# A seventh down chunk of each feed-forward network by seven products instead of eight, its sums folded block by block

### Which function is being tuned?

```python
x = x + jnp.square(jax.nn.relu(h @ w_up)) @ w_down          # first block
return rms_norm(x, norm_final)
...
hid = jnp.square(jax.nn.relu(n2 @ w_up_2))                   # second block
mlp_out = hid @ w_down_2
h = h + rms_norm_2(mlp_out, norm_mlp_post)
```

### What does the change do?

Down 6 becomes the seventh chunk by seven products; down 7 stays plain. Seven things follow from it.

- The weights of down 6 go to the `w_down` space instead of the two raw buffers; POOL makes four more sums, and ACT and DVE split seven tiles instead of four, in up 7.
- The split of the last chunk (kind "whole": four ACT copies to `act_hi`, four POOL subtractions to `act_lo`) stands ahead of down 6 instead of inside it. The small "whole" for one block of `a_hi` goes.
- The seven products of down 6 use four bank pairs, (4,5), (6,7), (0,1), (2,3), (4,5), (6,7), (2,3), instead of two.
- The fold leaves up 7. Its steps stand in DVE's list among the emptyings of these products, as many as before: eight additions in the first network, seven in the second.
- The splits of down 7's four weight tiles stand between the emptyings of products 0 to 3.
- The constants of the second block ("load2") and, in the second network, the residual ("unpark") are fetched once product 0's banks are empty. The residual goes to `x_late`, which lies over the `w_down` space; apply and the stores use it there.
- `fold_made` and the waits on it go.

```diff
 def seven(g):
     name, row0 = GROUPS[g][:2]
-    return name in ("w_down", "w_down_2") and row0 < FF - 2 * T
+    return name in ("w_down", "w_down_2") and row0 < FF - T
...
+        if last:
+            sums, held = None, self.count("lo_a", 4)
+            self.add("whole", held=held, sq=squared)
...
         for j in range(7):
-            bank = 4 + 2 * (j % 2)
+            bank = (4, 6, 0, 2, 4, 6, 2)[j] if last else 4 + 2 * (j % 2)
...
-        s.add("whole", held=s.count("lo_a", 1), sq=s.count("sq", 0), dst="parts")
-        up(after="fold")
-        after_last()
-        steps = s.bank_steps("add", "tok", "parts", rows=4, halves=2, dst=dst)
-        go(steps, 1)
-        s.add("whole", held=s.count("lo_a", 4), sq=s.count("sq", 0), dst="act")
-        go(steps, 16)
-        s.add("unpark", ready=ready(), dst=dst)
+        up()
+        for st in s.products(dst, last=True):
+            taken = filled_by(st)
+            if st.n == 0:
+                after_last(taken)
+                s.add("unpark", ready=taken, dst=dst)
+            s.add("fold", n=st.n, ready=taken, dst=dst)
         last(s.bank_steps("add", "tok", "act", rows=4, halves=2, dst=dst, by_tile=True))
...
             def fold(st):
+                q, (x11, x12, x21, x22) = sums_of[st.dst], quarters(st.dst)
+                if st.n > 0:
+                    wait_ready(dve, st.ready, None)
+                if st.n == 1:
+                    dve.tensor_tensor(x11, x11, q["q1"], ALU.add)
+                elif st.n == 2:
+                    then(dve.tensor_tensor(q["q6"], q["q6"], q["q1"], ALU.add))
+                elif st.n == 3:
+                    then(dve.tensor_tensor(q["q1"], q["q6"], q["q5"], ALU.add))
+                elif st.n == 4:
+                    then(dve.tensor_tensor(q["q7"], q["q7"], q["q6"], ALU.add))
+                    if st.dst == "y":
+                        dve.tensor_tensor(x22, q["q7"], q["q5"], ALU.add)
+                    else:
+                        then(dve.tensor_tensor(q["q5"], q["q7"], q["q5"], ALU.add))
+                        dve.tensor_tensor(x22, x22, q["q5"], ALU.add)
+                elif st.n == 5:
+                    dve.tensor_tensor(x12, x12, q["q1"], ALU.add)
+                elif st.n == 6:
+                    then(dve.tensor_tensor(x21, x21, q["q7"], ALU.add))
...
                 elif k == "unpark" and st.dst == "y":
-                    pool.wait_ge(fold_made, 2)
-                    wait_ready(pool, st.ready[0:1], turn)
-                    pool.dma_start(x[:].rearrange("q t d -> q (t d)"), x_dram).then_inc(x_again, 16)
+                    wait_ready(pool, st.ready, turn)
+                    pool.dma_start(x_late[:].rearrange("q t d -> q (t d)"), x_dram).then_inc(x_again, 16)
```

More of the change, by code:

```diff
@@ L152, in __init__ @@
         self.yg, self.banks_of = yg, banks_of
+        self.last = last
         self.mean, self.sq_sum = mean, sq_sum
@@ L374, in ahead, with products @@
         return out
-    def products(self, dst, first=False):
+    def products(self, dst, first=False, last=False):
         g = self.group
@@ L387, in products @@
         squared = self.count("sq", 0)
-        sums = self.add("sums", counts={"sum_a": 4}, sq=squared, held=self.count("lo_a", 0)).sum_a
-        held = self.count("lo_a", 7)
+        if last:
+            sums, held = None, self.count("lo_a", 4)
+            self.add("whole", held=held, sq=squared)
+        else:
+            sums = self.add("sums", counts={"sum_a": 4}, sq=squared, held=self.count("lo_a", 0)).sum_a
+            held = self.count("lo_a", 7)
         for j in range(7):
-            bank = 4 + 2 * (j % 2)
+            bank = (4, 6, 0, 2, 4, 6, 2)[j] if last else 4 + 2 * (j % 2)
             banks = (bank, bank + 1)
@@ L398, in products @@
             ends.append((bank + 1, self.cell(self.fills[bank + 1] + 1, ("bank", bank + 1))))
-            yield self.add("product", banks, n=j, dst=dst, first=first, splits=splits,
+            yield self.add("product", banks, n=j, dst=dst, first=first, last=last, splits=splits,
                            units=[self.placed(self.mine[j])], held=held, of=ends, sum_a=sums, sq=squared)
-        self.last_bank = 5
+        self.last_bank = bank + 1
 def at(count, turn, plus=0):
@@ L549, in run_mlp, with up @@
     def run_mlp(dst, after_last, last):
-        def up(after=None):
-            s.gemm("up", "T", "act", pairs=True, dst=dst, after=after)
+        def up():
+            s.gemm("up", "T", "act", pairs=True, dst=dst)
         def down(first=False):
@@ L763, in make_schedule @@
     s.gemm("up", "T", "act", ready=act_ready, pairs=True)
-    run_mlp("x", lambda: s.add("load2", ready=all_out()), first_end)
+    run_mlp("x", lambda taken: s.add("load2", ready=taken), first_end)
     go(s.project0, 16)
@@ L1152, in part_lo, with quarters @@
             eng.tensor_tensor(a_lo[:, j], parts[j], a_hi[:, j], ALU.subtract).then_inc(lo_a, 1)
+        def quarters(dst):
+            rows_of = {"x": x, "y": y}[dst]
+            return [rows_of[:, 2 * rows:2 * rows + 2, 512 * cols_:512 * cols_ + 512] for rows in range(2) for cols_ in range(2)]
         def copies_of(st):
@@ L1226, in _ @@
                     sp.wait_ge(out_made, 2 * tt + half + 1)
[L1227 removed]
+                    sp.dma_start(out[P * tt:P * tt + P, cols_of], x_late[:, tt, cols_of]).then_inc(stored, 16)
             sp.wait_ge(stored, 16 * 2 * TT)
@@ L1716, in handle @@
                     split(st, turn)
+                    if st.last:
+                        return
                     act.wait_ge(sq_made, at(st.sq, turn))
@@ L1725, in handle @@
                     act.wait_ge(lo_a, at(st.held, turn))
[L1726 to L1730, removed]
+                    for c in range(4):
+                        act.activation(act_hi[:, c, :], sq[:, c, :], ACT.Copy).then_inc(hi_a, 1)
                 elif k == "split":
@@ L1967, in gemm @@
                     split(st, turn)
-                if st.after == "fold" and st.bank == 0:
-                    fold(st)
                 b = st.bank
@@ L2030, in handle @@
                     split(st, turn)
+                elif k == "fold":
+                    fold(st)
                 elif k == "product":
@@ L2400, in handle @@
                     block_sums(pool, st, turn)
-                elif k == "product":
+                elif k == "product" and not st.last:
                     for j in (st.n - 1, st.n) if st.n == 6 else (st.n - 1,):
@@ L2405, in handle @@
                 elif k == "whole":
-                    pool.wait_ge(hi_a, at(st.held, turn, 1))
-                    if st.dst == "parts":
-                        pool.tensor_tensor(a_lo[:, 2], sq[:, 0:2, low_], a_hi[:, 2], ALU.subtract).then_inc(lo_a, 1)
-                    else:
-                        for c in range(4):
-                            pool.wait_ge(hi_a, at(st.held, turn, c + 1))
-                            pool.tensor_tensor(act_lo[:, c, :], sq[:, c, :], act_hi[:, c, :], ALU.subtract).then_inc(lo_a, 1)
+                    for c in range(4):
+                        pool.wait_ge(hi_a, at(st.held, turn, c + 1))
+                        pool.tensor_tensor(act_lo[:, c, :], sq[:, c, :], act_hi[:, c, :], ALU.subtract).then_inc(lo_a, 1)
                 elif k == "gemm":
```

28 lines of the change are left out of this document (6 added, 22 removed).

### What did one profiled run look like?

The page is one execution under the profiler, slowest core; times in us unless marked ns, Lnnn a source line. Parts: engine busy times, 40 slices in busy tenths (PEclk is TensorE's granted clock), DMA queues, the critical chain, the costliest instruction groups (busy, mean ns, idle before and its releaser), DMA issues.

```text
span 1565.7 us, 21038 instructions
## 1 busy us (share of the span) xinstructions
PE 1549.0 (99%) x7752; PEld 1303.1 (83%) x7752; DVE 987.3 (63%) x1188; ACT 662.7 (42%) x1092; POOL 482.6 (31%) x282
## 2 busy tenths in 40 slices
PE   8999999999999999999999999999999999999998
PEld 6888888888788888888888898988888988888886
DVE  5454876435477776876664747357356677777765
ACT  5352665244444443443533433643334453434342
POOL 2451000000037776752300000020013047767732
PEclk9999999999999999999999999999999999999999
DMA  6422136221313233215332132243334332213133
GB/s 247 150 70 79 41 108 191 79 81 54 135 54 108 108 108 107 107 55 160 89 106 83 55 95 71 92 162 105 111 124 147 135 108 102 89 45 135 67 116 120
DMA packets 44997, 164.35 MB, mean 105 GB/s; under 512 B 5584, under 2 KB 5784, under 8 KB 44272
## 3 DMA queue, kind: packets, MB, share of 16 engines
q1 hardware_dynamic: 40608, 144.82, 28.4%
q0 software_dynamic: 4304, 18.38, 3.4%
HBM read 158.89 MB, written 5.85 MB: 105 GB/s over the span
## 4 chain that ended last, share of the span: by engine, by line
PE 93%; DVE 4%; ACT 2%; DMA 1%; issue 1%; SPq 0%; DVEq 0%; ACTq 0%
PE banks L1235 29%; PE banks L1237 29%; PE banks L1236 29%; PE banks L1534 1%; PE banks L1413 1%; DVE nmax L2230 1%; DVE w_lo L1944 1%; DMA w_raw<-in_weights 1%; PE banks L1352 0%; PE banks L1596 0%; DVE banks L2229 0%; PE banks L1572 0%; PE banks L1564 0%; PE banks L1523 0%; DMA x_tok<-in_x 0%
## 5 line engine op out<-in xcount | busy, mean ns | idle before, releaser
L1235 PE MATMUL banks<-act_hi,w_hi 128*128 128x512 f32 (+1 forms) x1088 | 413.7, 380 | 3.1 <-DVE act_lo L2112 3.1
L1237 PE MATMUL banks<-act_hi,w_lo 128*128 128x512 f32 (+1 forms) x1088 | 410.3, 377 | 0.0
L1236 PE MATMUL banks<-act_lo,w_hi 128*128 128x512 f32 (+1 forms) x1088 | 410.2, 377 | 0.0
L1944 DVE TENSOR_TENSOR w_lo<-w_raw,w_hi 128x1024 fp32r<-128x1024 f32 x216 | 280.0, 1303 | 203.2 <-ACT w_hi L1632 199.8
L1632 ACT ACTIVATE w_hi<-w_raw 128x1024 fp32r<-128x1024 f32 x216 | 227.0, 1059 | 251.6 <-DMA w_raw<-in_weights 196.8
L1235 PEld LDWEIGHTS banks<-act_hi,w_hi 128*128 128x128 f32 x1088 | 204.9, 188 | 40.8 <-DVE w_lo L1944 1.6
L1237 PEld LDWEIGHTS banks<-act_hi,w_lo 128*128 128x128 f32 x1088 | 204.9, 188 | 37.7
L1236 PEld LDWEIGHTS banks<-act_lo,w_hi 128*128 128x128 f32 x1088 | 205.0, 188 | 36.4
L1235 PE MATMUL banks<-w_hi,a_hi 128*128 128x512 f32 x400 | 155.8, 389 | 0.0
L1237 PE MATMUL banks<-w_hi,a_lo 128*128 128x512 f32 x400 | 155.7, 389 | 0.0
L1236 PE MATMUL banks<-w_lo,a_hi 128*128 128x512 f32 x400 | 155.7, 389 | 0.0
(11 more groups left out here) (367 smaller groups left out, 2393.4 us busy)
## 6 DMA issues: line engine op xcount, KB each, us to landing
w_raw<-in_weights SPq DMA_DIRECT2D x216, 512.0 KB, 3.7
w_down<-in_weights SPq DMA_DIRECT2D x48, 512.0 KB, 6.4
wide<-share_dram POOLq DMA_DIRECT2D x3, 1024.0 KB, 10.2
x_tok<-in_x SPq DMA_DIRECT2D x4, 512.0 KB, 5.2
w_first<-in_weights SPq DMA_DIRECT2D x4, 512.0 KB, 8.5
x_tok<-in_x POOLq DMA_DIRECT2D x4, 512.0 KB, 5.0
x_dram<-x_tok POOLq DMA_DIRECT2D x1, 2048.0 KB, 8.1
x_tok<-x_dram POOLq DMA_DIRECT2D x1, 2048.0 KB, 8.5
```

Of the source, the lines that this page charges most:

```text
L1235: pe.matmul(out_ap, lhs[0], rhs[0], start=start, stop=False)
L1236: pe.matmul(out_ap, lhs[0], rhs[1], start=False, stop=False)
L1237: return pe.matmul(out_ap, lhs[1], rhs[0], start=False, stop=stop)
L1944: dve.tensor_tensor(w_lo[:, slot, :], landed(kind, raw), w_hi[:, slot, :], ALU.subtract).then_inc(lo_w, 1)
```

### How fast was the old version?

| | |
|---|---|
| Median of 3 runs | 1567.31 us (1567.03 to 1567.40) |
| The profiled execution: own time, span of its trace | 1567.51 us, 1565.70 us |
| PE busy | 1549.0 us, 99% of the span |
| DVE busy | 987.3 us, 63% |
| ACT busy, POOL busy | 662.7 us, 42%; 482.6 us, 31% |
| Granted PE clock | 1.00, and 0.50 at the very end |

### Did it help?

New time over old: 1.0027, so close to no change.

| | before | after |
|---|---|---|
| time, median (lowest to highest) | 1567.36 us (1566.95 to 1568.52, 11 runs) | 1571.54 us (1570.73 to 1572.78, 11 runs) |
| profiled execution: time, span | 1567.51, 1565.71 us | 1572.49, 1570.69 us |
| mean granted clock of PE | 0.999 | 0.997 |

The ratio is 1.0027 with a 95% interval of 1.0019 to 1.0036: the change makes the kernel 0.27% slower, 4.2 us by the medians.

A forecast was written before the change was run, and what follows sets the result against it. PE, busy 99% of the span, was taken as the bound, with DVE almost level before tile 0's transpose. 3.4 lost - 2.3 gained + 0.9 clock = +2.0 us, giving 1569.3 us; 8-in-10 range 1565.0 to 1573.0.

The forecast's parts named there:

- The case to which it gave most: Whole kernel: time within 0.2% (3.1 us) of before, DVE's queue late as worked out and the clock costing little; 52%.
- its second rival: Before tile 0's transpose: clock falls in the stall, stays low; decides near 3 us; 1570.0 to 1571.6 us; over 3.1 us: 31%.
- The gain on PE: Down 6, both networks: 84 matmuls instead of 96, 19.04 us, saving 2.72 us of PE per network, 5.44 in both.
- The fold's end: DVE, first network: fold ends 28.0 us after down 6 starts, 9 us behind PE's products.
- Bank 2: Down 7, tile 1, first network: PE wants bank 2 at +24.5, DVE empties it about +26.1; 1.6 us wait.
- Tile 0's transpose: First network: starts at +36.7 instead of +33.3 after down 6's start, so the network loses 3.4 us.
- The second network: One fold step fewer, fold ends at +26.8, PE waits 0.4 us for bank 2; gains 2.3 us (bounds 0.3 and 2.7).
- DVE catches up before the last tile: End of second network: half a tile takes PE 2.72 us, DVE one emptying of 0.69 and half a norm.
- The clock: A 5 us stall before the first network's transpose could lower PE's clock; taken as 0.9 us, between 0 and 1.6.
- the opening's 1.6: Program's opening: nine matmuls took 3.66 us against 2.04, a loss of 1.6 us, used as the clock term's upper bound.
- The upper bound of the first network's loss: First network, down 6 to tile 0's transpose: loss of 3.4 us lies between 1.4 and 6.5.
- the first rival: First network's fold: DVE keeps pace with 9.3 us to spare, the gain is whole, 1561.9 us; 12%.

The follow-up runs named there:

- The experiment without the fold: The changed kernel with the first network's eight fold steps left out, so its result lacks four products; 1563.18 us, ratio 0.9974 to the kernel before.
- that with two bank pairs: The changed kernel with down 6's seven products in two bank pairs instead of four, in both networks; 1573.20 us, ratio 1.0036 to the kernel before.
- three orders of DVE's list: The change (1571.54 us); lower-half fold steps behind tile 0's and 1's statistics (1568.32 us); that plus earlier scaling and a later last fold step (1568.22 us).
- alone it measured 1.3: Only the second network takes the change, the first keeps the code of before; 1565.95 us against 1567.27, ratio 0.9993.
- the run with three steps late: Only the second network changed, its three lower-half fold steps put behind the norms of tiles 0 and 1; 1565.67 us against 1567.42, ratio 0.9989.
- the first network alone: Only the first network takes the change, the second keeps the code of before; 1573.80 us against 1567.42, ratio 1.0038.

### Why the prediction came out as it did

It forecast 1569.3 us; 1571.5 came, slower as forecast and within the range, 2.2 us above the point. The case to which it gave most, within 0.2% (52%), did not come; slower by over 0.2%, to which it gave 36%, did, by the way of its second rival. Its steps:

- **The gain on PE**: down 6 in 19.04 us in both networks, no wait inside it, up 7 no longer than before (21.76). Right.
- **The fold's end**: +28.0 forecast, +28.44 measured. The parts less so: the first split's wait was 0.60 for 0.7; POOL's `act_lo` held a split (1.70) and a fold step (2.31), 1.55 us where I took 0.65; the third raw tile, for which I took 0.6, held nothing, as DVE had other work until it came. The two errors nearly cancel, so that the end came out so close is in part luck.
- **Bank 2**: 1.6 us forecast, 1.91 measured.
- **Tile 0's transpose**: +36.7 forecast, +36.95 measured; a loss of 3.63 for the 3.4 forecast. The experiment without the fold shows the cause, that with two bank pairs shows that banks have no part in it, and in three orders of DVE's list the gain stays away, though the loss shrinks.
- **The second network**: 2.3 us gained in the forecast, 1.5 in the trace (0.65 of wait for 0.4, 0.3 for PE to take up again, 0.27 at the end); alone it measured 1.3 by the medians. The step that failed is "DVE catches up before the last tile": it misses that by 0.3 us (the last bank's addition begins 0.99 us behind the last matmul's start, before 0.69), and the run with three steps late shows how little more it bears.
- **The clock**: this term of the sum is the one that was mis-sized, 0.9 for 2.75 us. The prediction took it "between 0 and the opening's 1.6", and that upper bound was too low; only its bounds of the whole sum and its second rival took the opening's loss twice. At the opening nine matmuls ran slow, here eight transposes and nine matmuls did. The row of the opening gives a granted clock of 1.00, so it does not show that the clock slowed those nine; their pace, 3.66 / 9 = 0.41 us, is near the 0.43 us of the matmuls at 0.50 here. What I had as the rival, that the clock falls in the stall and stays low for a while, is what happened, and its upper time, 1571.6, is what was measured. The length of stall by which it let that rival decide was no border, though: in the first network alone the clock fell behind a wait of 1.92 us. The rule of the Trainium skill, "TensorE: Matmul & The Clock Gate", section "Why this matters for your kernels", by which an idle gap between bursts of matmuls sends the clock back to half, agrees with the trace of the change: 0.50 behind 4.66 us. The 1.92 us are shorter than the gap that the section names, and there the measurement decides.

The rest of the sum (3.63 - 1.5 for 3.4 - 2.3) missed by 1.0 us.

Two places of the working were wrong without an effect on the forecast. The upper bound of the first network's loss is 7.3 us by the bounds given there (0.7 + 2.6 + 1.5 of waits put the fold's end at +30.8, and 9.8 behind it make +40.6 against 33.3), not 6.5, so the far end of all bounds is 1577.5. And the argument against the first rival, that the fold alone fills the 9.3 us to spare, counts part of it twice: the last three of the eight steps began behind 717.07 already (at 717.44, 718.70 and 719.84), so they are in the busy time of the earlier trace rows. That DVE did not keep pace stands all the same, by the 34.36 us above.

### What carries over to other kernels?

A matmul saved is worth its time only while the engine behind PE still keeps up. Work that was moved from a stage with 9 us of room into one with 9 us of room, which the change itself makes 2.7 us shorter, must be added up stage by stage, and not by the engine's 64% of the span. When the engine is full, the order of its list still decides how much is lost. Where DVE is full and POOL idle, look at what both would read: two-operand steps from SBUF did not run side by side on these two engines. And a stall of some microseconds on PE has to be priced twice, once as the wait and once as the slower matmuls behind it.

### What did the runs show of the hardware that was not expected?

- A stall of 4.66 us in the middle of the program brought PE's granted clock to 0.50 and cost 2.75 us more behind it; stalls of 4.00 and 4.10 us brought it down too, and cost 2.4 and 1.7. Shorter ones are not decided alike: behind a wait of 1.92 us it fell in one kernel and behind 1.91 at the same place it did not in another; behind 2.35 it fell, and behind 2.07 it did not. What tells these apart is open.
- Moving four additions of 128x1024 from DVE to POOL cost DVE about what it freed: each took 2.40 to 3.27 us on POOL for 1.23 on DVE, and made the two-operand step of DVE beside it up to 1.7 us longer (5.1 us in all, for 4.9 taken off).
